# Dividing the tokens in two around the norm phases of a two-layer encoder step

## What was changed

Tokens are divided into side A (the first 384, all of the prompt) and side B (256: 128 of the prompt and the 128 of the samples). The last FFN slice of each layer becomes `up7A`, `down7A`, `up7B`, `down7B`. In layer 1 alone, the last six tiles of `out` become `outA` and `outB`, and the first two slices become `up0A`, `down0A`, `up1A`, `down1A`, then the same for B. Each half job loads and divides its weight tiles itself, so these weights are loaded and divided twice. The norm steps of side A are put as hooks between the tiles of B's jobs, and those of B, in layer 1's middle, between the tiles of A's. At the layer boundary and at the end the norm steps of side B stand alone, behind the last tile. Output of A goes through `turn_out` beside `up7B` and `down7B`. The 26 transposes of `nsh` move ahead of the last retention product. The middle of layer 0 stays whole.

```diff
+CUT = 384
+HALVED_MID = (1,)
+HALVED_F = 7
-def jobs_of_layer():
+def jobs_of_layer(l):
...
-    jobs.append(("out", 8, 8, "v"))
-    for f in range(8):
-        jobs.append((f"up{f}", 4, 8, "a"))
-        jobs.append((f"down{f}", 8, 4, "v"))
-    return jobs
+    pair = lambda f, side="": [(f"up{f}{side}", 4, 8, "a"), (f"down{f}{side}", 8, 4, "v")]
+    if l in HALVED_MID:
+        jobs += [("out", 2, 8, "v"), ("outA", 6, 8, "v"), ("outB", 6, 8, "v")]
+        for side in "AB":
+            jobs += pair(0, side) + pair(1, side)
+    else:
+        jobs += [("out", 8, 8, "v")] + pair(0) + pair(1)
+    for f in range(2, HALVED_F):
+        jobs += pair(f)
+    return jobs + pair(HALVED_F, "A") + pair(HALVED_F, "B")
...
 # TensorE
+            def half_gemm(l, name, hooks=None, ready=None):
+                g0, (n, kt), cols = START[l, name], size_of(l, name), columns(name[-1])
+                for i in range(n):
+                    g, s = g0 + i, (g0 + i) % 2
+                    pe.wait_ge(lo_done, g + 1)
+                    psum_clear(g - 1)
+                    for k in range(kt):
+                        if name[:2] == "do" and i == 0:
+                            pe.wait_ge(tmp_used, UPS[l, "up" + name[4:]] + k + 1)
+                        if ready and i == 0 and k % 2 == 0:
+                            ready(k // 2)
+                        for n_, (w, part) in enumerate(((WH, 0), (WH, 1), (WL, 0))):
+                            last = mm(ps[:, 2 * s, 0:cols.stop - cols.start], w[:, s, k], operand_of(name, k, part)[:, cols],
+                                      start=(k == 0 and n_ == 0), stop=(k == kt - 1 and n_ == 2))
+                        if k == kt - 1:
+                            last.then_inc(mm_done, 1)
+                        if k % 2 and hooks and (i, k // 2) in hooks:
+                            hooks[i, k // 2]()
...
+                    half_gemm(l, f"up{last_f}B", {(0, 1): lambda: post_sum(l, "f", "A"), (0, 3): lambda: post_spread(l, "f", "A"),
+                                                  (2, 1): lambda: pre_sum(l + 1, "0", "A", (0, 1)), (3, 1): lambda: pre_sum(l + 1, "0", "A", (2, 3)),
+                                                  (3, 3): lambda: pre_spread(l + 1, "0", "A")})
+                    half_gemm(l, f"down{last_f}B")
...
+                post_sum(l, "f", "B")
+                post_spread(l, "f", "B")
+                if l < DEPTH - 1:
+                    pre_sum(l + 1, "0", "B", range(4))
+                    pre_spread(l + 1, "0", "B")
+                else:
+                    for j in range(4):
+                        turn_out("B", j)
...
 # VectorE
+            def post_step(l, tag, side, js):
+                for j in js:
+                    two = slice(2 * j, 2 * j + 2)
...
+                    tt(S1[:, two, cols], S1[:, two, cols], spread_bank(1, side)[:, None, :].to_broadcast([128, 2, cols.stop - cols.start]), MUL_)
+                    for t in (2 * j, 2 * j + 1):
+                        stt(X[:, t, prompt], S1[:, t, prompt], MUL[:, 2 * w + 1, t, 0:1], X[:, t, prompt], MUL_, ADD)
+                    if side == "B":
+                        tt(by_stream(S1[:, two]), by_stream(S1[:, two]), of_stream(MUL[:, 2 * w + 1, two]), MUL_)
+                        tt(by_stream(X[:, two]), by_stream(X[:, two]), by_stream(S1[:, two]), ADD)
...
+                if l < DEPTH - 1:
+                    half_gemm(l, f"up{f}B", {0: [lambda: post_step(l, "f", "A", (0, 1))],
+                                             1: [lambda: post_step(l, "f", "A", (2, 3)), lambda: modulated(l, "modn", (0, 48), ALL_SCALES[0:3])],
+                                             2: [lambda: pre_root(l + 1, "0", "A")], 3: [lambda: pre_step(l + 1, "0", "A", (0, 1))]})
+                    steps[0].append(lambda: pre_step(l + 1, "0", "A", (2,)))
+                    steps[1].append(lambda: pre_step(l + 1, "0", "A", (3,)))
+                    steps[2].append(lambda: pre_step(l + 1, "0", "A", (4,)))
```

More of the change, by code:

```diff
@@ L137, in jobs_of_layer, with size_of, ups_before @@
         jobs.append((f"bb{h}", 8, 4, "v"))
-    jobs.append(("out", 8, 8, "v"))
-    for f in range(8):
-        jobs.append((f"up{f}", 4, 8, "a"))
-        jobs.append((f"down{f}", 8, 4, "v"))
-    return jobs
+    pair = lambda f, side="": [(f"up{f}{side}", 4, 8, "a"), (f"down{f}{side}", 8, 4, "v")]
[8 more added lines that the diff above has]
+    return jobs + pair(HALVED_F, "A") + pair(HALVED_F, "B")
+def size_of(l, name):
+    return next((j[1], j[2]) for j in jobs_of_layer(l) if j[0] == name)
+def ups_before():
+    ups, n_ = {}, 0
+    for l in range(DEPTH):
+        for name, n, *_ in jobs_of_layer(l):
+            ups[l, name.replace("down", "up")] = ups.get((l, name.replace("down", "up")), n_)
+            n_ += n * name.startswith("up")
+    return ups
 def number_jobs():
@@ L194 @@
     "ve_ro": ["rope"],
+    "pe_po": ["sum", "root"],
+    "ve_po": ["q", "var", "rs", "x0", "x1", "x2", "x3"],
+    "ac_sq": [f"t{i}" for i in range(KD)],
+    "ac_po": ["sd"],
+    "pe_pn": ["sum", "root"],
+    "ve_pn": ["var", "rs", "hx0", "hx1", "h0", "hx2", "h1", "hx3", "h2", "h3"],
+    "ac_pn": ["sq0", "sq1", "sq2", "sq3", "sd", "hi0", "hi1", "hi2", "hi3"],
 }
@@ L509, in units_in @@
         def units_in(name):
[L511 removed]
+            n, kt = size_of(0, name)
             return n, kt // 2
@@ new lines, in post_sum, with pre_sum @@
+            def post_sum(l, tag, side):
+                n = post_chain(l, tag, side)
+                wait_stage(pe, "ve_po", n, "q")
+                for b in side_blocks(side):
+                    last = mm(token_sums(1)[:, b], ACC[:, 0, block_of(b)], ones[:, 0:2])
+                done(last, "pe_po", n, "sum")
+            def pre_sum(l, tag, side, js):
+                n, blocks = pre_chain(l, tag, side), side_blocks(side)
+                for j in js:
+                    wait_stage(pe, "ac_pn", n, f"sq{j}")
+                    for i in (2 * j, 2 * j + 1):
+                        for b in blocks:
+                            last = mm(token_sums(PRE_BANK[tag])[:, b], S1[:, i, block_of(b)], ones[:, 0:2], i == 0 and b == blocks[0], i == KD - 1)
+                if 3 in js:
+                    done(last, "pe_pn", n, "sum")
@@ new lines, in post_spread, with pre_spread @@
+            def post_spread(l, tag, side):
+                n, blocks = post_chain(l, tag, side), side_blocks(side)
+                wait_stage(pe, "ve_po", n, "rs")
+                for b in blocks:
+                    last = tr(spread_bank(1, side)[:, block_of(b - blocks[0])], RT[:, b, 0:1].to_broadcast([128, 128]))
+                done(last, "pe_po", n, "root")
+            def pre_spread(l, tag, side):
+                n, blocks = pre_chain(l, tag, side), side_blocks(side)
+                wait_stage(pe, "ve_pn", n, "rs")
+                for b in blocks:
+                    last = tr(spread_bank(PRE_BANK[tag], side)[:, block_of(b - blocks[0])], RT[:, b, 0:1].to_broadcast([128, 128]))
+                done(last, "pe_pn", n, "root")
@@ new lines, in turn_out @@
+            def turn_out(side, j):
+                blocks = side_blocks(side)
+                wait_stage(pe, "ve_po", post_chain(DEPTH - 1, "f", side), f"x{j}")
+                if j >= 2 and len(blocks) > 2:
+                    wait_mark(pe, "ac", DEPTH - 1, f"o{side}.{j - 2}")
+                elif side == "B":
+                    wait_mark(pe, "ac", DEPTH - 1, "oA.3")
+                for b in blocks:
+                    for k in range(2):
+                        last = tr(output_bank(j, side)[:, b - blocks[0], 128 * k:128 * k + 128], X[:, 2 * j + k, block_of(b)])
+                mark(last, DEPTH - 1, f"o{side}.{j}")
@@ L1361, in _ @@
                     ada(4)
-                pre_sums(l, "n0", "0")
                 if l == 0:
+                    pre_sums(l, "n0", "0")
                     ada(ADA_FIRST - 4)
                     ada_turn()
-                gemm(l, "lora", [(l, f"h0.{j}") for j in range(4)])
+                gemm(l, "lora", range(4))
                 gemm(l, "rkv0")
@@ L1463, in gemm @@
             def gemm(l, name, beside=None):
-                g0, n, kt = START[l, name], *next((j[1], j[2]) for j in jobs_of_layer() if j[0] == name)
-                t0 = 32 * l + (4 * int(name[2:]) if name[:2] == "up" else 0)
+                g0, t0 = START[l, name], UPS.get((l, name), 0)
                 def tile(g, i, s):
@@ L1533, in root, with half_gemm @@
                 mark(l, "sd" + tag)
+            def half_gemm(l, name, hooks=None):
+                g0, (n, kt), cols = START[l, name], size_of(l, name), columns(name[-1])
+                m = cols.stop - cols.start
+                for i in range(n):
+                    g, s = g0 + i, (g0 + i) % 2
+                    if name[:2] == "up":
+                        u = UPS[l, name] + i
+                        ac.wait_ge(mm_done, g + 1)
+                        if u >= 2:
```

(172 more changed lines are left out.)

274 lines of the change are left out of this document (188 added, 86 removed).

## What the kernel has to compute

```python
def _rms_norm(x, g):
    return x * lax.rsqrt(jnp.mean(x * x, axis=-1, keepdims=True) + NORM_EPS) * g

def _layer(x, c, ...):
    sh1, sc1, gt1, sh2, sc2, gt2 = split(silu(c) @ ada_w + ada_b, 6)
    h = _rms_norm(x, norm_pre[0]) * (1.0 + sc1) + sh1
    mix, ... = _token_mixer(h, ...)           # ends with merged @ w_out
    x = x + gt1 * _rms_norm(mix, norm_post[0])
    h = _rms_norm(x, norm_pre[1]) * (1.0 + sc2) + sh2
    f = square(relu(h @ w_ffn_up)) @ w_ffn_down
    return x + gt2 * _rms_norm(f, norm_post[1])
```

## The kernel as it stood

| quantity | before |
|---|---|
| median of 3 runs | 4248.9 us (4242.02 to 4253.87) |
| time of the profiled execution | 4244.55 us |
| its span | 4242.8 us |
| TensorE matmul busy | 4018.4 us (95%) |
| VectorE busy | 2001.1 us (47%) |
| ScalarE busy | 1384.9 us (33%) |
| HBM read / written | 344.48 MB / 96.45 MB |
| share of the chain that ended last | PE 86%, DVE 7%, ACT 3% |

### Its profile

The page is one execution under the profiler, slowest core; times in us unless marked ns, Lnnn a source line. Parts: engine busy times, 40 slices in busy tenths (PEclk is TensorE's granted clock), DMA queues, the critical chain, the costliest instruction groups (busy, mean ns, idle before and its releaser), DMA issues.

```text
span 4242.8 us, 84251 instructions
## 1 busy us (share of the span) xinstructions
PE 4018.4 (95%) x36066; PEld 3579.3 (84%) x36066; DVE 2001.1 (47%) x3180; ACT 1384.9 (33%) x2163; POOL 289.1 (7%) x463
## 2 busy tenths in 40 slices
PE   6999999999999998999989999999999999889997
PEld 5888888988876587999978888989888766889997
DVE  3545545544345544333355455445443455554344
ACT  4333333333222323222233343343333223232222
POOL 1000000000111010000100000000001110000000
PEclk8999999999999997999989999999999999989998
DMA  6222222222456473443421222212224555412222
GB/s 194 65 61 70 68 70 63 66 67 74 136 199 212 156 240 108 132 130 114 119 80 61 62 68 73 68 62 67 70 71 134 200 197 164 154 43 70 71 76 69
DMA packets 476462, 446.08 MB, mean 105 GB/s; under 512 B 18766, under 2 KB 408968, under 8 KB 475216
## 3 DMA queue, kind: packets, MB, share of 16 engines
q1 hardware_dynamic: 417136, 251.74, 19.5%
q0 software_dynamic: 41568, 155.70, 11.3%
q10 hardware_dynamic: 17408, 33.56, 2.1%
HBM read 344.48 MB, written 96.45 MB: 104 GB/s over the span
## 4 chain that ended last, share of the span: by engine, by line
PE 86%; DVE 7%; ACT 3%; issue 2%; DMA 2%; POOL 0%; DVEq 0%; ACTq 0%; SPq 0%; POOLq 0%
PE ps L750 84%; DVE scr L1973 3%; PE ps L754 3%; ACT scr L1429 1%; DMA scr<-in_ada_w_dram 1%; DVE w_lo L1986 1%; DVE scr L1975 1%; DVE h_lo L1973 1%; DVE lw L1973 1%; ACT w_hi L1442 0%; DVE acc L1973 0%; DMA w_raw<-in_w_branch_b_dram 0%; ACT scr L1579 0%; ACT L1429 0%; DVE acc L2389 0%
## 5 line engine op out<-in xcount | busy, mean ns | idle before, releaser
L750 PE MATMUL ps<-h_hi,w_hi 128*128 128x320 f32 x4544 | 1104.9, 325 | 76.8 <-DVEq L1981 30.9
L750 PE MATMUL ps<-h_lo,w_hi 128*128 128x320 f32 x4544 | 1043.2, 311 | 0.0
L750 PE MATMUL ps<-h_hi,w_lo 128*128 128x320 f32 x4544 | 1042.4, 311 | 0.0
L750 PEld LDWEIGHTS ps<-h_hi,w_hi 128*128 128x128 f32 x4544 | 749.5, 190 | 163.1 <-issue 139.6
L750 PEld LDWEIGHTS ps<-h_lo,w_hi 128*128 128x128 f32 x4544 | 767.4, 190 | 0.0
L750 PEld LDWEIGHTS ps<-h_hi,w_lo 128*128 128x128 f32 x4544 | 767.3, 190 | 0.0
L750 PE MATMUL ps<-scr 64*64 64x64 f32 (+10 forms) x13248 | 734.7, 252 | 13.4 <-DVEq L2123 11.3
L750 PEld LDWEIGHTS ps<-scr 64*64 64x64 f32 (+4 forms) x13248 | 516.7, 141 | 211.2 <-issue 169.5
L1442 ACT ACTIVATE w_hi<-w_raw 128x1024 fp32r<-128x1024 f32 (+1 forms) x468 | 410.7, 878 | 709.1 <-PE ps L750 681.7
L1986 DVE TENSOR_TENSOR w_lo<-w_raw,w_hi 128x1024 fp32r<-128x1024 f32 (+1 forms) x468 | 469.4, 1003 | 258.3 <-ACT w_hi L1442 238.8
L1429 ACT ACTIVATE scr<-ps 128x512 f32<-128x512 f32 (+9 forms) x723 | 343.8, 476 | 584.3 <-PE ps L750 398.6
(11 more groups left out here) (152 smaller groups left out, 3021.1 us busy)
## 6 DMA issues: line engine op xcount, KB each, us to landing
w_raw<-in_w_in_dram SPq DMA_DIRECT2D x180, 512.0 KB, 3.8
scr<-in_ada_w_dram POOLq DMA_DIRECT2D x40, 1024.0 KB, 6.4
scratch_z<-scr SPq DMA_DIRECT2D x124, 320.0 KB, 2.2
scr<-in_state_ret_dram POOLq DMA_DIRECT2D x64, 512.0 KB, 4.7
out_dram<-scr ACTq DMA_DIRECT2D x64, 512.0 KB, 3.0
w_raw<-in_w_ffn_up_dram SPq DMA_DIRECT2D x64, 512.0 KB, 4.1
w_raw<-in_w_ffn_down_dram SPq DMA_DIRECT2D x128, 256.0 KB, 2.7
scr<-scratch_z POOLq DMA_DIRECT2D x24, 1280.0 KB, 8.5
```

The source lines that it names most:

```text
L750: return pe.matmul(out, lhsT, rhs, start=start, stop=stop, skip_group_check=True)
```

## On the chip

Run time went up by 0.96%.

The changed kernel takes 4287.74 us (median of 4 runs, 4286.12 to 4298.51) against 4250.16 us of the kernel before on the same chip (4242.02 to 4253.87): ratio 1.0096, 95% interval 1.0074 to 1.0119. It is slower by about 38 us.

A forecast was written before the change was run, and what follows sets the result against it. TensorE was taken to pace the large products and to wait for VectorE and ScalarE at norm phases. Savings of 83 us against 63 us of added cost gave about 20 us less: 4228 us, between 4188 and 4260.

The forecast's parts named there:

- The saving: Open norm phases at boundary, end and layer 1's middle, with clock from shorter idle stretches: 83 us off in all.
- 5 us of clock: Whole kernel: shorter idle stretches were to give about 5 us of clock back.
- Layer 1's middle: Open norm phase in the middle of layer 1: it loses nearly all of its 39 us.
- The gap at the boundary: Layer boundary, B's norm left alone: 18 us remain, 23 less.
- the one at the end: Open norm phase at the kernel's end, B's norm left alone: 21 us remain, 16 less.
- The failing step: Half jobs at boundary, end and middle: all added costs beside their matmuls together lose 63 us.
- The price of halving alone: Two plain B pairs, a raw slot turning only every division plus load: about 15 us lost.
- the slot's turn: Half jobs' raw slot: division plus load takes 2.0 us per down tile instead of 1.4, 3.25 instead of 2.8 per up tile.
- The price of the steps: A's norm on VectorE beside B's jobs: 18 us lost at the boundary, 13 at the end, 14 in outB.
- B's steps beside up0A and down0A: Layer 1's middle, B's norm steps between A's tiles: some 3 us lost.
- The way to the other side: Hooks make three engines wait in turn, half-tile loads land later: B's jobs lose 100 us, 4266 us; slower given 0.18.

## Looking back

### Why the prediction was wrong

The prediction, 20 us faster with 4228 us, had the wrong sign: the kernel went from 4250 to 4288 us. The main cause is that the halved jobs grew by 117 us (292.0 to 409.5 us at the boundary, in layer 1's middle and at the end), while the open norm phases that the change shortens lost only 64 us (120.0 to 55.8).

- The saving: forecast 78 us of open time and 5 us of clock, measured 64 us. Layer 1's middle was right (39 us). The gap at the boundary is 27 us, not 18, the one at the end 24 us, not 21. Of the 27 us, 6 pass before B's first sum (4 in the kernel before): VectorE's last addition of squares stands behind the division of the next job's weight tile, whose load landed only at 2186.9. No clock came back: the mean granted clock is 0.970 after and 0.971 before, and where A's norm stands beside B's matmuls it was 0.77 to 0.88, while the same half jobs without steps ran at 1.00 there.
- The failing step was to price the half jobs at 63 us in all, as if beside B's matmuls only VectorE's summed work, or one raw slot's turn, could set the pace. They cost 117 us. With every norm step moved behind the jobs (4303.7 us in all), the jobs were still 41 us longer than whole ones; the remaining 76 us belong to the steps between the tiles.
- The price of halving alone, forecast as 15 us in two plain B pairs, was about right for these (18 us: 63.8 against 46 us of matmuls), and so was the slot's turn behind it, 2.0 us for a down tile of 1.4 us: in the run with no step between, load, high part and low part turned once in 4.07 us for two tiles of 2.9 us. But nothing was put down for A's plain half jobs. With no step between, the two halved slices in the middle took 142 us against 117 us for whole ones. A part is the load: without B's loads the kernel gained 12 to 15 us.
- The price of the steps was taken from VectorE as if it could work without pause and nothing else were added: 40 us for the boundary, 35 for the end, 30 for outB. Measured were 57, 43 and 37 us, 59 us above the same stretches without steps. TensorE's own timeline divides these 59 us. About 22 are A's sums over the channels and their spreading, small matmuls that stand in TensorE's queue between the tiles; the forecast put them at nothing. About 16 are later starts of the job's matmuls, most of them every 0.21 us at the lower clock instead of 0.12; the forecast had clock coming back. The last 21 are waits. In outB TensorE was busy for 32.6 of 36.7 us and never waited for a weight tile.
- The waits are largest at the boundary (16 us, 4 without steps). VectorE was busy for only 38 of the 57 us there: its low parts wait for ScalarE's high parts, and ScalarE's wait in its queue behind norm steps that wait for VectorE's, in rounds of 8.7 us for a tile of 2.9 us and of 4.8 us for one of 1.4 us. With those steps on 64 of 384 columns the waits fell to 8 us, 57 us became 46, and the kernel gained 27 to 28 us; with the steps dealt out evenly, 57 became 49 in the profile, and the total did not change. That the steps cost these 59 us is shown by the run without them; how they divide is read from the timeline, and no run moved A's small matmuls or the clock alone.
- B's steps beside up0A and down0A were put at 3 us. The A jobs there took 94.8 us, and 79.2 us with the steps moved away: 16 us.
- The way to the other side was named, the three engines waiting for one another and B's jobs losing 100 us, at 4266 us, and slower was given 0.18. The first half of it happened, and it was worse; the second, loads that land later, did not (4.0 and 2.8 us against 4.1 and 2.7). The rounds, and the sums on TensorE, could have been read from the order of the hooks.

Overlap itself gained little. All steps in the open gave 4303.7 us, with them between the tiles 4287.7 us: 86 us of open time were hidden (141.9 to 55.8), and 76 us of them came back as longer jobs. That net gain of 10 to 19 us (10 in the profiles, 16 by the times, 19 by the ratios to before) cannot pay for the 41 us of halving and the 22 us by which two chains of norm steps are longer than one. With layer 1's middle left whole the kernel took 4269.5 us: about half of the loss lies there, the other half at the boundary and the end.

### What to carry to other kernels

Work that is put beside matmuls is not free because the engine's mean busy share is 47%: ask which queue it enters, what stands behind it there that TensorE needs next, and whether two engines hand that on to each other; one round of these hand-overs must fit into one tile of matmuls. Count the moved work's own matmuls as well: between the tiles they stand in TensorE's queue and delay the job (here by 9 us in outB, whose own matmuls are 17 us). Dividing a tile's columns shortens TensorE's time for it but not its load and its division, so compare one turn of the buffer (here 4.07 us for two tiles) with the shortened matmuls (2.9 us) first. Price the split by itself, with nothing overlapped: here the run with the split alone was 57 us slower than the kernel before.

### What the runs showed of the hardware

The steps between the tiles also cost clock: in the same half jobs the granted clock was 1.00 without them and 0.82 (boundary) and 0.77 (outB) with them, and matmuls of 256 columns then started every 0.21 us in the slow part (from 2146 us on in the timeline after, behind 6.7 us with small matmuls and waits alone; the granted clock from 2144 to 2148 was 0.50) against 0.12 us. Twelve of A's small matmuls, 2 columns each, took 1.50 us at 2140.76, about as long as twelve of 256 columns at the higher clock (1.44 us). Even with B's weights not loaded and nothing between the tiles, eight down tiles of 256 columns took 13.7 us against 11.5 us at the pace of their matmuls; the reason is open.
